# The input stage of a hybrid attention and convolution block: another order of conv units, loads and scalings

## What was changed

The first four conv units are now (block 0, group 0), (block 0, group 1), (block 1, group 0), (block 1, group 1); from group 2 on blocks alternate as before. The parts go with the tiles differently: one part with each of tiles 4 to 7, three with each of tiles 8 to 11, then two as before. The loads of block 1's weights wait for the seventh tile of x (the second landing in buffer 0) instead of the sixth, tiles 4 to 6 wait for a part of block 0's weights, and tiles 9 and 10 for a part of block 1's. The units' buffers `u` and `sgz` go from three to four in the input stage; the fourth ones lie in the tiles `t2r`, which the heads use later. The norm weight is read as a column repeated along the free axis, so the tile `gexp` and the nine instructions that filled it are gone. ScalarE runs one Square on a constant tile before the first tile arrives. VectorE handles the first four tiles in pairs (two scalings, two evacuations), and tile 3 is scaled by both engines.

```diff
@@ -47,16 +47,37 @@
     yT_v = yT_d.rearrange("c p s -> p c s")
 
 
+    FIRST = [(0, 0), (0, 1), (1, 0), (1, 1)] + [(c, g) for g in range(2, NG) for c in range(2)]
+
     def unit_at(i):
-        if i < 2 * NG:
-            return i % 2, i // 2
-        return i // NG, i % NG
+        return FIRST[i] if i < 2 * NG else (i // NG, i % NG)
 
     def unit_of(c, g):
-        return 2 * g + c if c < 2 else c * NG + g
+        return FIRST.index((c, g)) if c < 2 else c * NG + g
 
     def unit_before(i):
-        return i - (2 if i < 2 * NG else 1)
+        c, g = unit_at(i)
+        return unit_of(c, g - 1)
+
+
+    def ring(i):
+        return i % 4 if i < 2 * NG else i % 3
+
+    def ring_before(i):
+        for j in range(i - 1, -1, -1):
+            if ring(j) == ring(i):
+                return j
+        return None
+
+
+    def parts_at(t):
+        if t < 4:
+            return []
+        if t < 8:
+            return [t - 4]
+        if t < 12:
+            return list(range(4 + 3 * (t - 8), 7 + 3 * (t - 8)))
+        return [16 + 2 * (t - 12), 17 + 2 * (t - 12)]
 
 
     def summed_with(i):
@@ -162,7 +183,6 @@
         T = [sb("T%d" % i, [128, 256], F32, side="right") for i in range(2)]
 
         with ExitStack() as p1:
-            gexp = sb("gexp", [128, KC, 128], F32, p1, "right")
             junk_x = sb("junk_x", [128, D], BF16, p1, "right")
             xt = [sb("xt%d" % i, [128, D], F32, p1, "right") for i in range(6)]
             xn = [sb("xn%d" % i, [128, D], BF16, p1, "right") for i in range(4)]
@@ -206,6 +226,9 @@
             yc = [sb("yc%d" % i, [128, 512], BF16, pf) for i in range(2)]
             sf = [sb("sf%d" % i, [128, 256], BF16, pf) for i in range(4)]
             ytok = [sb("ytok%d" % i, [128, 256], BF16, pf) for i in range(4)]
+
+        u.append(t2r[0][:].rearrange("p t v -> p (t v)")[:, 0:514])
+        sgz.append(t2r[1][:].rearrange("p t v -> p (t v)")[:, 0:512])
         with ExitStack() as py:
             y3 = sb("y3", [128, 2, S], BF16, py)
         wob = r4[1].bitcast(BF16)
...
@@ -304,16 +327,18 @@
                     if t >= 4:
                         if t % 4 == 0:
                             lowrank(t // 4 - 1)
-                        conv_part(2 * (t - 4))
+                    parts = parts_at(t)
+                    for p in parts[:(len(parts) + 1) // 2]:
+                        conv_part(p)
                     b = before(("x", t))
                     e.wait_ge(s_xd, t + 1)
-                    if t >= 4:
-                        e.wait_ge(s_xa, t - 3)
+                    if t >= 3:
+                        e.wait_ge(s_xa, t - 2)
                     for c in range(KC):
                         ins = e.transpose(psh[:, b, c * 128:(c + 1) * 128], xn[t % 4][:, c * 128:(c + 1) * 128], ident[:])
                     ins.then_inc(full_s[b], 1)
-                    if t >= 4:
-                        conv_part(2 * (t - 4) + 1)
+                    for p in parts[(len(parts) + 1) // 2:]:
+                        conv_part(p)
                 lowrank(NG - 1)
                 for p in range(2 * (NT - 4), 2 * NT):
                     conv_part(p)
@@ -542,10 +567,10 @@
                             e.wait_ge(*free(("conv", 4 * (i - 2) + 1)))
                         e.activation(out=hcs[i % 2][:], in_=ps[:, CONV_BANK[0], :], func=AF.Copy).then_inc(free_s[CONV_BANK[0]], 1)
                     elif part == 2:
-                        s = sgz[i % 3]
+                        s = sgz[ring(i)]
                         e.wait_ge(*full(("conv", p)))
-                        if i >= 3:
-                            e.wait_ge(s_yc, sum_no[i - 3] + 1)
+                        if ring_before(i) is not None:
+                            e.wait_ge(s_yc, sum_no[ring_before(i)] + 1)
                         e.activation(out=s[:], in_=ps[:, CONV_BANK[2], :], func=AF.Exp, scale=-1.0).then_inc(s_sgz, 1)
                         e.wait_ge(s_sgz, 3 * i + 1)
                         e.activation(out=s[:], in_=s[:], func=AF.Ln, bias=1.0, scale=1.0).then_inc(s_sgz, 1)
@@ -557,19 +582,22 @@
                     e.activation(out=lrT[:, g * 512:(g + 1) * 512], in_=ps[0:32, 6, :], func=AF.Copy).then_inc(free_s[6], 1)
 
 
+                e.wait_ge(s_cst, 2)
+                e.activation(out=junk_o[:, 0:128], in_=ident[:], func=AF.Square)
                 for t in range(NT):
                     e.wait_ge(s_x[t % 6], 16 * (t // 6 + 1))
                     rms_rstd(t, xt[t % 6][:], D, junk_x[:])
-                    if t >= 4:
-                        e.wait_ge(*full(("x", t - 4)))
+                    if t >= 3:
+                        if t >= 4:
+                            e.wait_ge(*full(("x", t - 4)))
                         e.wait_ge(s_rstd, t + 1)
                         e.activation(out=xn[t % 4][:, 0:512], in_=xt[t % 6][:, 0:512], func=AF.Copy, scale=stat_cols(t)[2]).then_inc(s_xa, 1)
                     if t >= 6:
                         if t % 4 == 2:
                             lr_evac(t // 4 - 1)
-                        conv_part(2 * (t - 6))
-                        conv_part(2 * (t - 6) + 1)
-                for p in range(2 * (NT - 6), 2 * (NT - 4)):
+                        for p in parts_at(t - 2):
+                            conv_part(p)
+                for p in parts_at(NT - 2) + parts_at(NT - 1):
                     conv_part(p)
                 lr_evac(NG - 1)
                 for p in range(2 * (NT - 4), 2 * NT):
@@ -694,14 +722,14 @@
                 def conv_part(p):
                     i, part = divmod(p, 4)
                     b = CONV_BANK[part]
-                    s = sgz[i % 3]
+                    s = sgz[ring(i)]
                     if part:
                         e.wait_ge(*full(("conv", p)))
                     if part == 1:
                         e.wait_ge(*free(("conv", p - 1)))
-                        if i >= 3:
-                            e.wait_ge(s_tc, sum_no[i - 3] + 1)
-                        e.tensor_tensor(out=u[i % 3][:, 1:513], in0=ps[:, b, :], in1=hcs[i % 2][:], op=ALU.mult).then_inc(free_s[b], 1)
+                        if ring_before(i) is not None:
+                            e.wait_ge(s_tc, sum_no[ring_before(i)] + 1)
+                        e.tensor_tensor(out=u[ring(i)][:, 1:513], in0=ps[:, b, :], in1=hcs[i % 2][:], op=ALU.mult).then_inc(free_s[b], 1)
                     elif part == 2:
                         e.wait_ge(s_sgz, 3 * i + 3)
                         e.tensor_tensor(out=s[:], in0=ps[:, b, :], in1=s[:], op=ALU.mult).then_inc(free_s[b], 1)
...
@@ -725,31 +753,32 @@
 
                 e.wait_ge(s_ld, 16)
                 e.tensor_scalar(out=nbias[:], in0=bgk, scalar1=-1.0, scalar2=None, op0=ALU.mult).then_inc(s_nb, 1)
-                e.wait_ge(s_cst, 3)
-                for c in range(KC):
-                    e.tensor_scalar(out=gexp[:, c, :], in0=gexp[:, c, :], scalar1=gcol[:, c:c + 1], scalar2=None,
-                                    op0=ALU.mult).then_inc(s_gexp, 1)
-                e.wait_ge(s_gexp, KC)
-
                 def x_evac(t):
                     e.wait_ge(*full(("x", t)))
                     e.tensor_tensor(out=hT[:, t // 4, :, (t % 4) * 128:(t % 4 + 1) * 128],
                                     in0=psh[:, 4 + t % 2, :].rearrange("p (c t) -> p c t", c=KC),
-                                    in1=gexp[:], op=ALU.mult).then_inc(free_s[4 + t % 2], 1)
-
-                for t in range(NT + 2):
+                                    in1=gcol.unsqueeze(2).to_broadcast([128, KC, 128]), op=ALU.mult).then_inc(free_s[4 + t % 2], 1)
+
+                def x_scale(t):
+                    if t >= 4:
+                        e.wait_ge(*full(("x", t - 4)))
+                    e.wait_ge(s_rstd, t + 1)
+                    left = 512 if t >= 3 else 0
+                    e.tensor_scalar(out=xn[t % 4][:, left:D], in0=xt[t % 6][:, left:D], scalar1=stat_cols(t)[2], scalar2=None,
+                                    op0=ALU.mult).then_inc(s_xd, 1)
+
+                for t in (0, 2):
+                    x_scale(t)
+                    x_scale(t + 1)
+                    x_evac(t)
+                    x_evac(t + 1)
+                for t in range(4, NT + 2):
                     if t < NT:
-                        if t >= 4:
-                            e.wait_ge(*full(("x", t - 4)))
-                        e.wait_ge(s_rstd, t + 1)
-                        left = 512 if t >= 4 else 0
-                        e.tensor_scalar(out=xn[t % 4][:, left:D], in0=xt[t % 6][:, left:D], scalar1=stat_cols(t)[2], scalar2=None,
-                                        op0=ALU.mult).then_inc(s_xd, 1)
-                    if t >= 2:
+                        x_scale(t)
+                    if t >= 6:
                         x_evac(t - 2)
-                    if t >= 6:
-                        conv_part(2 * (t - 6))
-                        conv_part(2 * (t - 6) + 1)
+                        for p in parts_at(t - 2):
```

(50 more changed lines are left out.)

## The computation

```python
def rmsnorm(x, g):
    xf = x.astype(jnp.float32)
    y = xf * lax.rsqrt(jnp.mean(xf * xf, axis=-1, keepdims=True) + EPS)
    return (y * g.astype(jnp.float32)).astype(x.dtype)
...
def hybrid_mixer(h, w_in, ...):
    proj = jnp.einsum('bsd,de->bse', h, w_in)
    (q, k, v, z_a, lr_f, lr_b, b_gate, c_gate, h_c, z_c) = jnp.split(proj, idx, axis=-1)
    ...
    o = o_fwd + o_bwd                      # gated linear attention, both directions
    o = o * lax.rsqrt(jnp.mean(o * o, axis=-1, keepdims=True) + EPS) * gla_norm_g
    y_a = o * jax.nn.silu(z_a)
    u = c_gate * h_c                       # short convolution of width 3
    up = jnp.pad(u, ((0, 0), (1, 1), (0, 0)))
    conv = (conv_w[0] * up[:, :-2] + conv_w[1] * up[:, 1:-1] + conv_w[2] * up[:, 2:]) + conv_b
    y_c = b_gate * conv * jax.nn.silu(z_c)
    y = jnp.concatenate([y_a, y_c], axis=-1)
    return jnp.einsum('bse,ed->bsd', y, w_out)

def reference(x, norm_g, w_in, ...):       # DEPTH = 1; x is (8, 4096, 1024) float32
    h = rmsnorm(x, norm_g[0])
    x = x + hybrid_mixer(h, w_in[0], ...)
    return rmsnorm(x, final_g)
```

## Baseline

| what | value |
|---|---|
| median of 3 runs | 1271.91 us (1270.21 to 1273.46) |
| the profiled execution's own time | 1274.75 us |
| span of its slowest core (core 5) | 1272.9 us |
| spans of the 8 cores | 1261.5 to 1272.9 us |
| mean granted TensorE clock, core 5 | 0.979 |
| busy: TensorE, VectorE, ScalarE, GpSimd | 94%, 61%, 55%, 35% of the span |
| DMA, mean | 104 GB/s; 132.19 MB in all |

### Profiler output for the unedited kernel

The page is one execution under the profiler, slowest core; times in us unless marked ns, Lnnn a source line. Parts: engine busy times, 40 slices in busy tenths (PEclk is TensorE's granted clock), DMA queues, the critical chain, the costliest instruction groups (busy, mean ns, idle before and its releaser), DMA issues.

```text
span 1272.9 us, 23459 instructions; the slowest of 8 cores (1261.5 to 1272.9 us)
## 1 busy us (share of the span) xinstructions
PE 1190.8 (94%) x6384; PEld 577.5 (45%) x6384; DVE 777.2 (61%) x1313; ACT 694.3 (55%) x1549; POOL 446.6 (35%) x682
## 2 busy tenths in 40 slices
PE   4999989999999999999999999997999798899996
PEld 2444444445454444454544445443444344344442
DVE  4577676766666677566667666665667445353342
ACT  5677557755455776454567755555777343331211
POOL 3133343345455233654533346444233322120000
PEclk9999999999999999999999999999999899989998
DMA  9456133205251010643311027263345435665662
GB/s 233 125 146 174 24 66 59 58 12 98 67 94 48 34 51 18 89 95 74 65 45 50 34 27 124 84 165 105 80 100 141 125 119 192 219 207 190 214 208 91
DMA packets 64814, 132.19 MB, mean 104 GB/s; under 512 B 5776, under 2 KB 38704, under 8 KB 64432
## 3 DMA queue, kind: packets, MB, share of 16 engines
q1 hardware_dynamic: 49600, 97.04, 24.4%
q0 software_dynamic: 15088, 33.66, 14.6%
HBM read 101.41 MB, written 46.14 MB: 116 GB/s over the span
## 4 chain that ended last, share of the span: by engine, by line
PE 79%; DMA 8%; DVE 4%; issue 4%; ACT 3%; POOL 1%; SPq 1%; DVEq 0%; ACTq 0%; POOLq 0%
PE ps L287 29%; PE ps L360 17%; PE ps L494 15%; PE ps L340 4%; PE ps L346 4%; DMA x<-x 2%; DMA r<-w_out 2%; DMA wc<-w_cv 2%; PE ps L393 1%; PE ps L299 1%; DMA xt<-x 1%; PE ps L460 1%; PE ps L403 1%; PE ps L445 1%; PE ps L313 1%
## 5 line engine op out<-in xcount | busy, mean ns | idle before, releaser
L287 PE MATMUL ps<-hT,wc 128*128 128x512 bf16 x2048 | 471.4, 383 | 7.0 <-DVE T L829 4.1
L287 PEld LDWEIGHTS ps<-hT,wc 128*128 128x128 bf16 x2048 | 198.8, 99 | 229.0 <-issue 21.3
L360 PE MATMUL ps<-whd,hT 128*128 128x512 bf16 x1024 | 234.4, 383 | 3.0 <-DVE t2r L803 3.0
L494 PE MATMUL ps<-wo,yt 128*128 128x512 bf16 x896 | 211.4, 389 | 0.0
L1031 POOL TENSOR_TENSOR yc<-t,sgz 128x512 bf16<-128x512 f32 x64 | 85.0, 1328 | 226.0 <-DVE t L722 221.8
L1067 POOL TENSOR_SCALAR sf<-T,Dall 128x256 bf16<-128x256 f32 x124 | 114.0, 919 | 129.9 <-DVE T L855 127.1
L360 PEld LDWEIGHTS ps<-whd,hT 128*128 128x128 bf16 x1024 | 98.5, 99 | 120.8 <-issue 15.3
L1059 POOL TENSOR_SCALAR sbs<-T,Dall 128x256 bf16<-128x256 f32 x124 | 113.0, 922 | 73.4 <-DVE T L829 72.0
L494 PEld LDWEIGHTS ps<-wo,yt 128*128 128x128 bf16 x896 | 88.4, 100 | 105.2 <-issue 10.4
L929 DVE TENSOR_TENSOR r<-ps,x 128x512 f32<-128x512 f32 x64 | 44.0, 690 | 139.5 <-PE ps L494 90.7
L707 DVE TENSOR_TENSOR sgz<-ps,sgz 128x512 f32<-128x512 f32 x64 | 44.3, 692 | 131.1 <-ACT sgz L553 131.1
(11 more groups left out here) (105 smaller groups left out, 1837.5 us busy)
## 6 DMA issues: line engine op xcount, KB each, us to landing
xt<-x SPq DMA_DIRECT2D x32, 512.0 KB, 7.2
x<-x SPq DMA_DIRECT2D x32, 512.0 KB, 6.3
out<-r POOLq DMA_DIRECT2D x32, 512.0 KB, 3.2
t_scratch<-t2r SPq DMA_DIRECT2D x24, 512.0 KB, 3.0
t2r<-t_scratch SPq DMA_DIRECT2D x24, 512.0 KB, 5.1
wc<-w_cv POOLq DMA_DIRECT2D x32, 256.0 KB, 7.3
yT_scratch<-yc SPq DMA_DIRECT2D x64, 128.0 KB, 2.6
yt<-yT_scratch SPq DMA_DIRECT2D x16, 512.0 KB, 6.6
```

What stands on the lines that cost most here:

```text
L287: ins = e.matmul(ps[:, b, :], lhsT=wc[c % 2][:, part, k, :], rhs=hT[:, g, k, :], start=(k == 0), stop=(k == KC - 1))
L360: ins = e.matmul(ps[:, b + j, :], lhsT=hT[:, group_of(r), k, tt * 128:(tt + 1) * 128], rhs=whd[:, k, 256:768], start=(k == 0), stop=(k == ...
L494: ins = e.matmul(ps[:, b, :], lhsT=lhsT, rhs=wo[:, wo_at(c), half * 512:(half + 1) * 512], start=(c == 8), stop=(c == 7))
```

## Timing with the edit

Run time went up by 0.54%.

The changed kernel takes 1280.14 us (median of 4 runs, 1277.41 to 1282.19) against 1272.32 us for the kernel before: a ratio of 1.0054, 95% interval 1.0035 to 1.0072. It is slower by some 7 us. The profiled execution took 1277.41 us; its slowest core, core 1, has a span of 1275.7 us. TensorE's busy time over the whole span hardly moved (1190.8 us before, 1190.7 after).

A forecast was written before the change was run, and what follows sets the result against it. The prediction took TensorE's waits for data in the input stage as the bound: 20.7 us lost instead of 25.7, with a cold clock's 1 us offset by a quicker start, gives minus 5 us: 1267.0 us, from 1262.5 to 1271.5.

The forecast's parts named there:

- the prediction forecast 20.7 us and counted 25.7 us in the kernel before: Input stage: TensorE time lost before the second low-rank product, 20.7 us with the change instead of 25.7.
- TensorE alone sets the pace behind the start: From 43.1 us the chain of waits is TensorE's own work, so input-stage losses or savings reach the end.
- the first low-rank product comes earlier, near 17 us: Input stage, TensorE: the first low-rank product starts near 17 us instead of 20.32.
- the evacuation of tile 7 behind the scaling of tile 9 would hold TensorE: Input stage: VectorE's evacuation of tile 7, issued behind tile 9's scaling, holds TensorE until about 33 us.
- 28 us of transfers in a stream: Input loads: tiles and weight parts needed before the second group flows, 28 us, started some 4 us late: about 32.
- The clock behind that wait: TensorE behind the wait for tile 7: a cold clock may take 1 us more; a quicker start may return 1.
- the 3.57 us of the first low-rank product in the kernel before: Kernel before, input stage: the clock makes the low-rank product take 3.57 us, part of the 25.7 us lost.
- The strongest way to the other side: Tile 9's wait for block 1's second part lengthens the gap, the clock falls: 1276 us; slower overall given 0.07.
- the new order is worth some 5 us: Input stage: reordering TensorE's unchanged work and bytes sums to minus 5 us.

## Review

### Why the change was slower and the prediction wrong

The prediction was 1267.0 us, 5 us under the kernel before; the changed kernel took 1280.1 us, 7.8 us above it.

The main cause: the change makes loads of x wait for conv weights, which turns a stream of transfers into a chain of loads each issued after the one before has landed, and VectorE's order of work hands the delay to TensorE, because the evacuation of tile 7 into `hT` stands behind a conv part and the scaling of tile 9. TensorE's second low-rank product, which needs tiles 4 to 7 in `hT`, then starts at 42 to 46 us, with only 12.3 us of work done by then (five products of 1.73 us and eight tiles' transposes of 0.45 us): 30 to 34 us are lost, where the prediction forecast 20.7 us and counted 25.7 us in the kernel before. With those waits alone deleted the kernel took 1270.2 us, a ratio of 0.9962 (0.9946 to 0.9978) to the kernel before, where the change as it was took 1280.1 us, a ratio of 1.0054 (1.0035 to 1.0072).

Point by point:

- That TensorE alone sets the pace behind the start, so that a loss there reaches the end: right in the mean of the cores. The attention heads' first product starts 7.1 us later, and the time is 7.8 us longer; in all eight kernels measured the mean span of the cores is 1097 to 1099 us more than that start. It is not so core by core: the cores of one execution differ by some 12 us behind the input stage.
- That the first low-rank product comes earlier, near 17 us: right in direction, 17.4 to 19.9 us by core against 20.0 to 21.1 before; near 17 on the best core only.
- That the evacuation of tile 7 behind the scaling of tile 9 would hold TensorE: right in mechanism, wrong in size, and this is the step that failed. The forecast was 33 us, from 28 us of transfers in a stream at 1.7 us a tile and 1.8 us a weight part, begun 4 us late. That is the price of queued transfers. The change forbids queueing just there: on core 0 four loads in a row (a weight part, tile 6, a weight part, tile 9) took 8.39, 8.46, 6.73 and 5.10 us, 28.7 us together, where the stream's price for four would be 7.0. (In the kernel before each load of x takes even longer, 11.0 us in the median of core 5, but several are in flight at once.) Tile 9 landed at 42.1 us, and the second low-rank product started at 45.8 us there instead of 33.
- A second term was missing, put at nothing without a reason: ScalarE's work on the tiles behind a late tile 4. ScalarE needs 2.44 to 2.75 us for each tile (Square 1.06, its accumulator read 0.19, Ln 0.20, Exp 0.20, half a scaling 0.72, and gaps), plus conv work in between. It waited until 23.0 to 26.1 us for tile 4, which waits for a weight part, where in the kernel before it began that tile at 14.1 us (core 5); from 23.3 us on core 1, tiles 4 to 9 took it to 40.4 us. So two chains ended close together at one instruction (with the waits of tiles 9 and 10 deleted the second low-rank product started only 0.4 us earlier on core 0, and 0.6 us in the mean of the cores), and removing one wait alone could not show the loss: without the waits of tiles 9 and 10 the kernel took 1280.4 us, without those of tiles 4 to 6 1276.8 us, with all gone 1270.2 us.
- The clock behind that wait was put at 1 us and cost 1.7. Behind the 6.00 us wait (core 1) the low-rank product took 3.57 us, and the granted clock was 0.50, that is 1.2 GHz, from 42.27 to 46.00 us; behind a wait of 1.48 us, in the kernel where tiles 4 to 6 don't wait and tile 7 is evacuated ahead of tile 9's scaling, it took 1.89 us at a granted clock of 1.00, 2.4 GHz. The Trainium skill, TensorE: Matmul & The Clock Gate, Part 1, gives these two levels, the lower one for an idle array. The trace agrees, with 0.50 behind 6.00 us without work. The prediction also put the 3.57 us of the first low-rank product in the kernel before down to the clock; that is not shown, since the granted clock reads 1.00 there (20 to 24 us, core 5), while it reads 0.66 from 34 to 39 us, around the conv part of 3.54 us.
- The strongest way to the other side was named rightly, tile 9's wait with the clock falling behind it, but was put at 1276 us and the chance of slower at 0.07. The wait was in the diff, and the chain from it to TensorE was written down in the prediction itself; only its size came from a stream that it breaks.
- That the new order is worth some 5 us came out for the order once the tiles come in time (with the quicker start beside it), though not for the change. With tiles 4 to 6 not waiting and tile 7 evacuated ahead of tile 9's scaling, the same order of units took 1267.7 us, a ratio of 0.9949 (0.9932 to 0.9967), and its second low-rank product came at 32.3 to 33.6 us; with the old order, spread and loads and the rest of the change kept the kernel took 1272.0 us.

The Trainium skill, DMA: Bandwidth & Descriptors, Anatomy of one DMA — SWDGE (gpsimd) path, gives about 2.0 us of fixed cost for one DMA issued from GpSimd beside its bytes over 436 GB/s; for the 256 KB that the profile gives for a weight part that is an estimate of 2.6 us by the Trainium skill. The two weight parts of that chain on core 0 took 8.39 and 6.73 us, with other loads in flight; the measurement decides. The Trainium skill, DMA: Bandwidth & Descriptors, Queues, rings and completion order, says that each DMA engine serves its queues in turn, packet by packet. That would make a load of x share the engines with weight loads in flight; that this is what stretched these loads no run here separates.

What stays open: how much of the gain of the faster variants comes from the paired start (VectorE takes the first four tiles two by two) and the early table load (ScalarE's Square on a constant tile), which bring nothing under the old order. There the last wait is for block 1's weights, at 41 to 45 us by core, and would hide a gain ahead of it.

### What to carry to other kernels

A wait put on a load to keep it out of another load's way makes the two a chain: price every link by its time from issue to landing under load (4.6 to 8.5 us in the two chains shown here), not by its share of the stream (1.7 us), and count how many links stand ahead of the next instruction that needs the last one. On an engine whose instructions run in the order of the code, as VectorE's did here, ask what stands ahead of the instruction that frees the busiest engine, here the scaling of a tile two ahead. Where two chains end at the same instruction, taking one away shows a part of the loss or none (no gain in the median and 3.4 us here), and both together show it (9.9 us). Before the one that ended last is blamed, look how long its engine waited at that link: ScalarE waited 0.53 us for tile 9 on core 0, and that is all that taking the wait away could give there.

### What the runs showed of the hardware

The evacuation with the norm weight read as a column repeated along the free axis takes VectorE 1.22 us for 128x1024, as it did with a full tile (1.21 to 1.23 us). In the one profiled execution of the changed kernel the cores differ by their place: on cores 0, 2, 4 and 6 the second low-rank product started at 45.8 to 46.5 us, on 1, 3, 5 and 7 at 42.2 to 42.7 us; tile 4 reached core 0 at 26.1 us and core 1 at 23.2 us. With tile 7 evacuated first it was again one core of each pair 0-1, 2-3, 4-5 and 6-7 that was later, by 1.4 to 3.2 us, but not always the same one. In the kernel before, the heads start within 2.5 us on all cores. Why the chained loads part the cores of a pair, no run here tells. The low-rank product, 8 matmuls of 128x512, took 3.57 us at a granted clock of 0.50 and 1.89 us at 1.00.
